# More quadrants turned by transposing transfers, and spilled splits in later slots

## What was changed

The last two quadrants (m = 2 and 3) of all eight up pairs go by transposing transfer (before: m = 3 of seven of them), and m = 3 of the gate and mixer pairs too (before: none). In an up pair the second transfer shares its landing buffer with the first, and so waits until the first is joined. The splits of the spilled sets and of two direct ones, and the sums formed between them, stand in other slots.

```diff
 def by_transfer(q):
-    return 2 if KINDS[q] == GATED else int(KINDS[q] == UP and q < NQP - 1)
+    return 2 if KINDS[q] in (GATED, UP) else 1
+JOINED = [sum(by_transfer(p) for p in range(q) if KINDS[p] != GATED) for q in range(NQP + 1)]
...
-SPLIT_AT = {(0, 4): 0, (0, 6): 1, (0, 8): 2, (0, 10): 3, (0, 12): 4, (1, 0): 5, (1, 3): 6}
-FORM_AT = {(0, 9): (0, 1), (0, 12): (2,), (1, 1): (3,)}
+SPLIT_AT = {(0, 6): 0, (0, 9): 1, (0, 11): 2, (0, 12): 3, (1, 0): 4, (1, 1): 5, (1, 4): 6}
+FORM_AT = {(0, 11): (0, 1), (0, 13): (2,), (1, 2): (3,)}
...
-    DIRECT_SPLIT.update({(_v, 8): (_d, L11), (_v, 9): (_d, S1), (_v, 11): (_d, S2), (_v, 12): (_d, L12),
-                         (_v, 13): (_d, S3), (_v + 1, 1): (_d, S4), (_v + 1, 3): (_d, L22)})
-    DIRECT_FORM.update({(_v, 8): (_d, (0,)), (_v, 10): (_d, (1,)), (_v, 11): (_d, (2,)), (_v, 12): (_d, (3,))})
+    DIRECT_SPLIT.update({(_v, 7): (_d, L11), (_v, 10): (_d, S1), (_v, 12): (_d, S2), (_v, 13): (_d, L12),
+                         (_v + 1, 0): (_d, S3), (_v + 1, 1): (_d, S4), (_v + 1, 3): (_d, L22)})
+    DIRECT_FORM.update({(_v, 9): (_d, (0,)), (_v, 11): (_d, (1,)), (_v, 12): (_d, (2,)), (_v, 13): (_d, (3,))})
...
                         sp.wait_ge(planes_out, 2 * n + 2)
-                        i = plane_set(q, n - TRANSFERS[q])
-                        sp.dma_start_transpose(planes_t[i][:], planes[i][:].rearrange("p z e -> p (z e)")).then_inc(planes_in[i], 16)
+                        m = n - TRANSFERS[q] + {GATED: 0, UP: 2}.get(KINDS[q], 3)
+                        i = turned_set(q, m)
+                        if KINDS[q] == UP and m == 3:
+                            sp.wait_ge(merged, 2 * (JOINED[q] + 1))
+                        sp.dma_start_transpose(planes_t[i][:], planes[plane_set(q, m)][:].rearrange("p z e -> p (z e)")).then_inc(planes_in[i], 16)
...
-            def square_planes(q):
-                act.wait_ge(planes_in[2], 16 * (q - UP0 + 1))
+            def join_planes(q, o, m=3):
+                if q == NQP - 1:
+                    act.wait_ge(planes_in[3], 16 * (m - 1))
+                else:
+                    act.wait_ge(planes_in[2], 16 * (JOINED[q] + (m - 1 if KINDS[q] == UP else 1)))
                 quads_free(act, q)
-                o = quad["L21"]
                 words = o.bitcast(U16).rearrange("p a (t z) -> p z (a t)", z=2)
                 for z in range(2):
-                    nc.scalar.activation(words[:, z], turned_words(q, 3, z).rearrange("p a t -> p (a t)"),
+                    nc.scalar.activation(words[:, z], turned_words(q, m, z).rearrange("p a t -> p (a t)"),
                                          ACT.Copy).then_inc(merged, 1)
-                act.wait_ge(merged, 2 * (q - UP0 + 1))
+            def square_planes(q, m):
+                o = quad[{2: "L12", 3: "L21"}[m]]
+                join_planes(q, o, m)
+                act.wait_ge(merged, 2 * (JOINED[q] + m - 1))
                 o = o.rearrange("p a t -> p (a t)")
                 nc.scalar.activation(o, o, ACT.Square).then_inc(quad_ready, 1)
+            def take_mixed_planes(q):
+                join_planes(q, quad["L21"])
+                act.wait_ge(merged, 2 * (JOINED[q] + 1))
+                for i in range(NT):
+                    tile = MLP + NT * (q - MIX0) + i
+                    o = quad["L21"][:, i, :]
+                    ins = nc.scalar.activation(o, o, ACT.Copy, scale=cols[:, tile:tile + 1])
+                ins.then_inc(quad_ready, 1)
...
-                        if kind == UP and s in (3, 5, 6):
-                            square_quad(q - 1, {3: 0, 5: 1, 6: 2}[s])
-                        if kind == UP and by_transfer(q - 1) and s == 5:
+                        if kind == UP and s in (3, 5):
+                            square_quad(q - 1, {3: 0, 5: 1}[s])
+                        if kind != GATED and by_transfer(q - 1) == 1 and s == 5:
                             put_planes(q - 1, 3)
-                        if kind == UP and s == 7 and not by_transfer(q - 1):
-                            square_quad(q - 1, 3)
-                        if kind == UP and by_transfer(q - 1) and s == 8:
-                            square_planes(q - 1)
+                        if kind == UP and s in (4, 7 if v == V_DOWN else 6):
+                            put_planes(q - 1, 2 if s == 4 else 3)
+                        if kind == UP and s in ((8, 11) if v == V_DOWN else (7, 10)):
+                            square_planes(q - 1, 2 if s < 10 else 3)
+                        if kind == GATE and s == 8:
+                            join_planes(q - 1, joined[:])
+                        if kind == MIXED and s == 8:
+                            take_mixed_planes(q - 1)
...
+            def gate_joined(q):
+                dve.wait_ge(merged, 2 * (JOINED[q] + 1))
+                dve.wait_ge(y_step, 2 * FORMED_U[q])
+                o = quad["L21"]
+                nc.vector.tensor_tensor(o, joined[:], o, ALU.mult).then_inc(quad_ready, 1)
```

More of the change, by code:

```diff
@@ L217, in conv_mlp_layer @@
         u_pad = at("u_pad", ACTS2 + 24 * KB, [P, NT, CW - 1 + S])
-        PLANES_AT = (STAGE + 4 * KB, STAGE + 12 * KB, ACTS2 + 24 * KB)
-        TURNED_AT = (STAGE + 8 * KB, STAGE + 16 * KB, ACTS2 + 28 * KB)
+        PLANES_AT = (STAGE + 4 * KB, STAGE + 12 * KB, ACTS2 + 24 * KB, ACTS2, QUADS + 8 * KB)
+        TURNED_AT = (STAGE + 8 * KB, STAGE + 16 * KB, ACTS2 + 28 * KB, ACTS2 + 4 * KB)
         planes = [at(f"planes{i}", where, [P, 2, 2 * BW], U16) for i, where in enumerate(PLANES_AT)]
@@ L226, in conv_mlp_layer @@
         later2 = at("later2", STAGE + 12 * KB, [P, 2, NT, HALF])
+        joined = at("joined", PLANES_AT[2], [P, NT, HALF])
         direct_s = at("direct_s", STAGE, [P, NT, HALF])
@@ L283, in conv_mlp_layer @@
         planes_out = sem("planes_out")
-        planes_in = [sem(f"planes_in{i}") for i in range(3)]
+        planes_in = [sem(f"planes_in{i}") for i in range(4)]
         merged = sem("merged")
@@ L374, in plane_set, with turned_set @@
         def plane_set(q, m):
-            return m if KINDS[q] == GATED else 2
+            if KINDS[q] == GATED:
+                return m
+            return 3 if q == NQP - 1 else 4 if KINDS[q] == UP and m == 2 else 2
+        def turned_set(q, m):
+            return 2 if plane_set(q, m) == 4 else plane_set(q, m)
         def sums_of(q):
@@ L504, in _ @@
                     if v == V_DOWN and j == L22:
+                        sp.wait_ge(quad_ready, TURNS[NQP])
                         load_mixed("11", x11)
@@ L669, in place_read @@
                     act.wait_ge(u_formed, FORMED_U[q] + (2, 4, 2, 4)[m])
+                elif m < 4 - by_transfer(q):
+                    act.wait_ge(quad_turned, TURNED[q] + m + 1)
                 else:
-                    act.wait_ge(quad_turned, TURNED[q] + m + 1)
+                    act.wait_ge(planes_out, 2 * TRANSFERS[q + 1])
                 if KINDS[q] == MIXED:
@@ L724, in put_planes @@
                             act.wait_ge(spilled[i], 16 * stage_uses(1, i))
+                elif KINDS[q] == MIXED:
+                    act.wait_ge(added, pair_added(q) + FINISHED[m])
                 else:
                     act.wait_ge(rectified, RECTIFIED[q] + 2 * m + 2)
-                first, _, _, _, _, l22 = sums_of(q)
-                held = first if KINDS[q] == GATED and m == 0 else l22
+                    act.wait_ge(y_step, 2 * FORMED_U[q])
+                    if KINDS[q] == UP and m == 2:
+                        quads_free(act, q)
+                        act.wait_ge(quad_turned, TURNED[q] + 1)
+                    if q == NQP - 1:
+                        product_done(act, V_DOWN - 1, L11)
+                        if m == 3:
+                            act.wait_ge(planes_in[3], 16)
+                first, _, _, _, s4, l22 = sums_of(q)
+                held = first if KINDS[q] == GATED and m == 0 else s4 if m == 2 else l22
                 words = held[:].bitcast(U16).rearrange("p t (b c z) -> p z b t c", c=P, z=2)
@@ L734, in turned_words @@
             def turned_words(q, m, z):
-                return planes_t[plane_set(q, m)][:, 2 * NT * z:2 * NT * (z + 1)]
-            def square_planes(q):
-                act.wait_ge(planes_in[2], 16 * (q - UP0 + 1))
+                return planes_t[turned_set(q, m)][:, 2 * NT * z:2 * NT * (z + 1)]
+            def join_planes(q, o, m=3):
+                if q == NQP - 1:
+                    act.wait_ge(planes_in[3], 16 * (m - 1))
+                else:
+                    act.wait_ge(planes_in[2], 16 * (JOINED[q] + (m - 1 if KINDS[q] == UP else 1)))
                 quads_free(act, q)
-                o = quad["L21"]
                 words = o.bitcast(U16).rearrange("p a (t z) -> p z (a t)", z=2)
                 for z in range(2):
-                    nc.scalar.activation(words[:, z], turned_words(q, 3, z).rearrange("p a t -> p (a t)"),
+                    nc.scalar.activation(words[:, z], turned_words(q, m, z).rearrange("p a t -> p (a t)"),
```

(26 more changed lines are left out.)

## The program it belongs to

```python
def short_conv_mixer(h, w_in, conv_w, w_out):
    b_gate, c_gate, v = jnp.split(h @ w_in, 3, axis=-1)
    u = c_gate * v
    y = lax.conv_general_dilated(u, conv_w[:, None, :], window_strides=(1,), padding=[(CONV_WIDTH - 1, 0)],
                                 dimension_numbers=('NWC', 'WIO', 'NWC'), feature_group_count=d)
    return (b_gate * y) @ w_out

def squared_relu_mlp(h, w1, w2):
    a = jax.nn.relu(h @ w1)
    return (a * a) @ w2

x = x + short_conv_mixer(rmsnorm(x, mix_norm), conv_w_in, conv_w, conv_w_out)
x = x + squared_relu_mlp(rmsnorm(x, mlp_norm), mlp_w1, mlp_w2)
```

## Baseline

| | before |
|---|---|
| device time, median of 3 | 1896.21 us (1895.91 to 1896.45) |
| profiled execution: time / span | 1895.67 us / 1893.9 us |
| busy TensorE / VectorE / ScalarE / GpSimd | 1885.1 / 1677.6 / 1060.2 / 150.9 us |
| granted TensorE clock | 1.00 |
| idle of TensorE ahead of the 7728 matmuls of L1324 | 2.5 us |
| TensorE transposes (L1355), eight for one quadrant | 328 |
| spill store by GpSimd, issue to landing, median | 9.3 us |

### Profiler output for the unedited kernel

The page is one execution under the profiler, slowest core; times in us unless marked ns, Lnnn a source line. Parts: engine busy times, 40 slices in busy tenths (PEclk is TensorE's granted clock), DMA queues, the critical chain, the costliest instruction groups (busy, mean ns, idle before and its releaser), DMA issues.

```text
span 1893.9 us, 22247 instructions
## 1 busy us (share of the span) xinstructions
PE 1885.1 (100%) x8476; PEld 1561.7 (82%) x8476; DVE 1677.6 (89%) x1500; ACT 1060.2 (56%) x1134; POOL 150.9 (8%) x242
## 2 busy tenths in 40 slices
PE   9999999999999999999999999999999999999999
PEld 8888888888888888888888888888888888888887
DVE  6688999899999898989989899898998889788878
ACT  6474664755548577586675866755444333433332
POOL 0100011000011111120111201100000000000000
PEclk9999999999999999999999999999999999999999
DMA  9795768859677966887968879699988878877783
GB/s 370 262 289 146 268 215 317 258 142 357 198 204 287 351 239 209 321 295 238 362 221 316 294 239 363 223 398 401 359 342 342 337 289 315 353 308 283 293 327 119
DMA packets 153946, 542.05 MB, mean 286 GB/s; under 512 B 44528, under 2 KB 48624, under 8 KB 128880
## 3 DMA queue, kind: packets, MB, share of 16 engines
q1 hardware_dynamic: 119712, 416.85, 57.9%
q0 software_dynamic: 33984, 123.75, 21.4%
q10 hardware_dynamic: 144, 0.04, 0.0%
HBM read 438.35 MB, written 94.37 MB: 281 GB/s over the span
## 4 chain that ended last, share of the span: by engine, by line
PE 93%; DVE 4%; issue 1%; DMA 1%; ACT 0%; SPq 0%; DVEq 0%; ACTq 0%
PE pair L1324 87%; PE pair L1337 5%; PE pair L1355 2%; DVE ring L1022 1%; DMA raw<-in_turns 1%; DVE raw L1016 1%; DVE sum_l_mix L1053 0%; DVE sum L1053 0%; DVE sum L1051 0%; DVE sum_first_mix L1065 0%; DVE quads L920 0%; DVE stage L1003 0%; ACT ring L663 0%; DVE sum_l_mix L1065 0%; DVE sum_first_mix L1053 0%
## 5 line engine op out<-in xcount | busy, mean ns | idle before, releaser
L1324 PE MATMUL pair<-ring,act 128*128 128x512 f32 x7728 | 1765.4, 390 | 2.5 <-DVE ring L1022 1.4
L1324 PEld LDWEIGHTS pair<-ring,act 128*128 128x128 f32 x7728 | 1447.0, 188 | 304.3 <-issue 5.3
L663 ACT ACTIVATE ring<-raw 128x1024 fp32r<-128x1024 f32 x659 | 695.5, 1058 | 758.6 <-PE pair L1324 480.1
L1022 DVE TENSOR_TENSOR ring<-raw,ring 128x1024 fp32r<-128x1024 f32 x659 | 791.4, 1221 | 153.5 <-ACT ring L663 151.7
L1016 DVE TENSOR_TENSOR raw<-raw 128x1024 f32<-128x1024 f32 x312 | 367.8, 1220 | 9.4 <-DMA raw<-in_turns 1.2
L530 POOL DMA_DIRECT2D spill<-stage x136 | 78.6, 617 | 486.4 <-ACT stage L802 370.9
L543 POOL DMA_DIRECT2D raw<-in_turns x56 | 50.4, 1053 | 696.2 <-DVE raw L1016 696.2
L1003 DVE TENSOR_TENSOR stage<-quads,stage 128x1024 fp32r<-128x1024 f32 x68 | 83.1, 1222 | 24.7 <-ACT stage L802 23.1
L1337 PE MATMUL pair<-ring,act 128*128 128x512 f32 x384 | 87.6, 390 | 1.2 <-DVE ring L933 1.2
L1337 PEld LDWEIGHTS pair<-ring,act 128*128 128x128 f32 x384 | 71.9, 188 | 16.5 <-issue 1.6
L802 ACT ACTIVATE stage<-quads 128x1024 fp32r<-128x1024 f32 x68 | 71.5, 1051 | 15.9 <-DVE quads L920 6.9
(11 more groups left out here) (109 smaller groups left out, 539.9 us busy)
## 6 DMA issues: line engine op xcount, KB each, us to landing
raw<-in_turns SPq DMA_DIRECT2D x191, 1024.0 KB, 7.4
act<-spill SPq DMA_DIRECT2D x290, 512.0 KB, 6.8
spill<-stage POOLq DMA_DIRECT2D x136, 512.0 KB, 9.3
act<-act_kept SPq DMA_DIRECT2D x74, 512.0 KB, 8.6
raw<-in_turns POOLq DMA_DIRECT2D x56, 512.0 KB, 8.6
act_kept<-act POOLq DMA_DIRECT2D x28, 512.0 KB, 9.8
x_tok<-in_x SPq DMA_DIRECT2D x4, 1024.0 KB, 14.1
x<-mixed SPq DMA_DIRECT2D x8, 512.0 KB, 15.5
```

Source lines behind the costliest of these rows:

```text
L663: nc.scalar.activation(ring[g % RING][:, 0], raw[:, raw_of(v, s), 2 * (s % 2):2 * (s % 2) + 2, :], ACT.Copy).then_inc(hi_ready, 1)
L1022: nc.vector.tensor_tensor(ring[g % RING][:, 1], raw[:, raw_of(v, s), 2 * (s % 2):2 * (s % 2) + 2, :], ring[g % RING][:, 0].bitcast(F32), A ...
L1324: mm = nc.tensor.matmul(bank, stationary, moving, start=(opens and k == 0 and n == 0), stop=(closes and k == NT - 1 and n == 2))
```

## A guess before measuring

The prediction took TensorE to bound the kernel, busy for all 79.1 us of an up pair. Stalls of 36 us less 13.4 us saved gave +23 us: 1919 us, range 1885 to 1945.

## Timing with the edit

The kernel now needs 5.5% more time.

The changed kernel took 1999.62 us (1999.11 to 2000.43, four runs) against 1896.06 us (four runs): 103.6 us slower, a ratio of 1.0548, 95% interval 1.0532 to 1.0563.

What follows compares the result with a forecast made beforehand.

Steps and rivals of the forecast that it cites:

- Thirteen quadrants leave TensorE, worth 13.4 us: On TensorE's path: thirteen quadrants at 1.03 us per eight transposes save 13.4 us, if the weight ring stays full.
- ScalarE gets some 4.6 us more in an up pair and is late with the weights of slots 8 and 11: In the even turn: plane copies, joins and squares add some 4.6 us on ScalarE ahead of those weight copies.
- The fifth split falls behind T1 and T3 in GpSimd's queue, and the last split lacks its buffer: At the turn boundary: the last split needs its buffer about three slots later, less than a store's 9.3 us.
- the idling of VectorE: Ahead of slot 18's weights: VectorE idles an estimated 4 to 7 us, against about 1 us of slack.
- 4 us of stall for each of nine sets, 36 us in all: Over the nine spilled sets: a stall put at 4 us each, 36 us before the 13.4 us saving.
- The ring rides out the bursts, 1884 us: Strongest opposing case: the weight ring absorbs the bursts and TensorE keeps its saving, 1884 us; faster was given 0.24.

## Review

### Why the prediction was wrong

The main cause of the measured 103.6 us is that the splits of the spilled sets, and the sums formed between them, were moved to later slots: with only the new slots, and all quadrants turned as before, the kernel was already 80.3 us slower. The two halves of the change share part of their cost: the transfers with the spilled splits in their former slots cost 58.5 us by themselves (1954.38 us, with only the two direct sets in the new slots), so the new slots add 45.2 us to the transfers, and the transfers 23.5 us to the new slots.

A large part of the loss is an order in GpSimd's program. The fifth of the seven splits of a set now falls on the first slot of the odd turn, its store stands behind the transfer that makes the weight sum T3, and that waits for the sum T1; VectorE then waits 6.9 us for the buffer in the last split, TensorE runs dry for 6.2 us, and runs at about half its clock after that. With only the fifth split's stores put ahead of T3, the changed kernel took 1953.85 us instead of 1999.62, 45.8 us less, and the kernel with the new slots and no added transfer 1938.95 instead of 1976.16, 37.2 us less.

The prediction, point by point:

- *Thirteen quadrants leave TensorE, worth 13.4 us.* 104 transposes are gone, and those that stay still take 1.03 us for eight. The saving did not reach the end: the transfers added 23.5 us net to the kernel with the new slots (1976.16 to 1999.62 us), and 14.9 us where the fifth split's stores were put first (1938.95 to 1953.85).
- *ScalarE gets some 4.6 us more in an up pair and is late with the weights of slots 8 and 11.* ScalarE's busy time rose by 52.6 us, 4.0 for each of the 13 quadrants. TensorE does wait there: 0.92 us after the first join, and 2.22 us for a product that ScalarE copies late, after it idled for 1.7 us until a sum was formed. But this was named first, and beside the new slots it is the smaller part: 23.5 us against 80.3.
- *The fifth split falls behind T1 and T3 in GpSimd's queue, and the last split lacks its buffer.* The mechanism was right. Its size was not: it got no term of its own beside the idling of VectorE. It measured 6.9 us in one up pair. The store went out some 8 us after its data were ready (964.3 to 972.4 us) and landed 13.6 us after its issue, not in the 9.3 us of the median; the kernel before already showed 13.8 and 15.7 us for the stores at this place. The DMA engines were full throughout: they moved 415 to 428 GB/s from 957 to 973 us, and 272 to 359 from 973 to 985, while the store was under way. The Trainium skill, DMA: Bandwidth & Descriptors (Where 436 GB/s comes from) gives 435 GB/s as the ceiling of the ports, and the windows up to 973 us lie just below it; they lie above the 358 GB/s or so that it gives as the limit of transfers with HBM, so there the trace differs.
- *4 us of stall for each of nine sets, 36 us in all.* This is the step that failed. An up pair grew by about 12.1 us net, so its stalls were some 13.1 us (12.1 + 1.03 saved), three times the term; nine times 13.1 less 13.4 is 104.5 us, close to the measured 103.6. In the pair shown TensorE was idle for 9.7 us, and three stalls that add up instead of hiding in one another make 9.3 of them: 0.92 us after the late join, 2.22 for the late copy and 6.18 for the buffer. The new slots alone, with no transfer added, already cost 80.3 / 9 = 8.9 us for each set, which the sum did not price.
- *The clock.* The prediction had no term for it. After 6.2 us dry, TensorE ran 11 matmuls in 4 us at a granted 0.52, then 20 in the next 4 at 1.00: about 2 us for this stall. The Trainium skill, TensorE: Matmul & The Clock Gate (HAM oscillation — how this bites in real kernels) describes a matmul kernel that pays this after each wait for a DMA; the trace agrees for the longest stall of the up pair shown, where VectorE waited for a store.
- *The ring rides out the bursts, 1884 us.* It did not: with the old slots and the new transfers TensorE still ran dry for 3.88 us in an up pair, and the kernel took 1954.38 us.

What stays open: with the new slots, the old way of turning and the store first, 43.1 us are left. The trace shows ScalarE waiting 3.4 us for a late sum and 2.2 us for a stage buffer, and TensorE dry for 2.99 us in a pair; the splits now lie in four of five neighbouring slots, with five buffers. That the crowding alone makes these 43 us was read from the trace and not isolated, and neither were the new slots of the two direct sets.

### What to carry to other kernels

When work is moved across a boundary of the schedule, look at every queue that it passes through in program order: here a store with its data ready waited some 8 us behind an unrelated transfer in the same engine's program, and it was the next user of the buffer that paid. Before moving a producer closer to a consumer, count for each reused buffer the time from the store's issue to the next write, and take the landing time of the stretch with full DMA engines, not the median. Where the matmul engine runs dry for microseconds, look at the granted clock behind the stall: here about 2 us more were lost at half clock.

### What the runs showed of the hardware

TensorE's granted clock did not fall at every stall: after 2.22 us dry at 962.45 us it stayed at 1.00 in the changed kernel, while after 6.18 us dry it was at 0.52, and in the kernel with new slots, no added transfer and the store first, after 2.99 us dry, at 0.57 in the 4 us around its restart at 948.45 us (the line below). The mean clock did not follow the number of transposes: it was 0.989 with the new slots alone and all transposes kept, and 0.995 with 104 of them gone and the store first.

```profile
948.00:952.00 4.00, 3.55 (x9) 2.80 (x10) 3.91 (x5) 0.08 (x1) 0.03 (x1) 0.57 1.04 379
```
